# Splitting each expert row's low part between two engines, with the first row, the last rows and several waits rearranged

## The diff under test

The low part of every expert row from 1 to 127 is formed half by GpSimd (columns 0 to 511) and half by VectorE (512 to 1023); row 0 stays with GpSimd. Row 0 is copied while the queries are still being computed, and its product stands ahead of the first sub-key scores. The second pass takes the last four rows first (`out_row`), straight from `st`, so these make no trip to HBM. Products that need the low part of an activation (`rows`, and the gate product of the mixer) come last in their group and wait for it only there; the mixer's gate weights are split earlier. The rotary embedding uses two wide multiplications in place of four. GpSimd waits at two chunks (`pause`), until the rotary embedding and the norm before cross attention are through. Four further call sites of `rows` change as the one shown, and ScalarE's `turn_cols` as VectorE's.

```diff
-        if n < P and n % 2 == 0:
-            return s_ulg, n // 2 + 1
-        return s_ulv, n // 2 + 1 if n < P else P // 2 + n - P + 1
+        if n == 0:
+            return [(s_ulg, 1)]
+        return [(s_ulg, n + 1), (s_ulv, n)] if n < P else [(s_ulv, n)]
+    def out_row(i):
+        return (P - 4 + i) % P
...
                 if t == 0:
-                    e.wait_ge(ready[c][0], ready[c][1])
+                    e.wait_ge(ready[0], ready[2][c])
...
                     b = 2 * t + q
-                    for kk in range(2):
-                        w0 = kk * D + q * 512
-                        for m, (l, w) in enumerate(((H, wh), (H, wl), (L, wh))):
+                    for m, (l, w) in enumerate(((H, wh), (H, wl), (L, wh))):
+                        if b == 0 and m == 2:
+                            e.wait_ge(ready[1], ready[2][c])
+                        for kk in range(2):
+                            w0 = kk * D + q * 512
...
                 if t == 0 and kk == 0:
-                    e.wait_ge(ready[c][0], ready[c][1])
+                    e.wait_ge(ready[0], ready[2][c])
...
                 for m, (l, w) in enumerate(((H, wh), (H, wl), (L, wh))):
+                    if t == 0 and kk == 0 and m == 2:
+                        e.wait_ge(ready[1], ready[2][c])
...
                 yield
-            yield from rows(first("wo"), range(4), oH, oL, [(s_oL, c + 1) for c in range(4)],
+            yield from rows(first("wo"), range(4), oH, oL, (s_oH, s_oL, [c + 1 for c in range(4)]),
...
-        e.wait_ge(s_gwl, 2)
+        e.wait_ge(s_gwh, 1)
         e.wait_ge(s_mem, 7)
-        for k in range(KT):
-            gh, gl_ = (flat2(w[:, k, :, :])[:, 0:36] for w in (gwH, gwL))
-            e.matmul(ps[0][0:36, 0:S], gh, xH[:, k, :], start=k == 0, stop=False)
-            e.matmul(ps[0][0:36, 0:S], gh, xL[:, k, :], start=False, stop=False)
-            r = e.matmul(ps[0][0:36, 0:S], gl_, xH[:, k, :], start=False, stop=k == KT - 1)
+        for w, x in ((gwH, xH), (gwH, xL), (gwL, xH)):
+            if w is gwL:
+                e.wait_ge(s_gwl, 2)
+            for k in range(KT):
+                r = e.matmul(ps[0][0:36, 0:S], flat2(w[:, k, :, :])[:, 0:36], x[:, k, :],
+                             start=x is xH and w is gwH and k == 0, stop=w is gwL and k == KT - 1)
...
             b, wh, wl = 4 + i % 2, uH[i % US], uL[i % US]
-            sig, v = expert_low(i)
-            e.wait_ge(sig, v)
+            for sig, v in expert_low(i):
+                e.wait_ge(sig, v)
+            if i == 0:
+                e.wait_ge(s_qL, 5)
...
             p = plan[i]
-            if i < 8:
+            if 0 < i < 8:
...
             expert_in(i)
+            if i == 0:
+                sub_scores(0, 0)
...
             wh, wl = uH[(P + i) % US], uL[(P + i) % US]
-            sig, v = expert_low(P + i)
             e.wait_ge(s_gL, i + 1)
-            e.wait_ge(sig, v)
+            for sig, v in expert_low(P + i):
+                e.wait_ge(sig, v)
...
                 if b == 0:
-                    sig, v = expert_low(P + i)
                     e.wait_ge(s_gL, i + 1)
-                    e.wait_ge(sig, v)
+                    for sig, v in expert_low(P + i):
+                        e.wait_ge(sig, v)
...
-        turn_cols(win, T_WIN, xH, range(M[3], 8))
-        e.wait_ge(s_gw, 48)
-        e.wait_ge(s_gwl, 1)
-        e.activation(gwH[:, :, :, 0:4], gwt[:, :, :].rearrange("p k (g n) -> p k g n", g=2), ACT.Copy).then_inc(s_gwh, 1)
+        def gate_weights():
+            e.wait_ge(s_gw, 48)
+            e.wait_ge(s_gwl, 1)
+            e.activation(gwH[:, :, :, 0:4], gwt[:, :, :].rearrange("p k (g n) -> p k g n", g=2), ACT.Copy).then_inc(s_gwh, 1)
+        turn_cols(win, T_WIN, xH, range(M[3], 8), gate_weights)
...
+        def usplit(n):
+            if n >= 2 * P:
+                return
+            k = n % UR
+            e.wait_ge(s_u[k], 16 * (n // UR + 1))
+            if n < US - 1:
+                e.wait_ge(low(NCH - 1), LO[NCH - 1] + 1)
+            elif n == US - 1:
+                e.wait_ge(s_used, NCH - 2)
+            else:
+                sig, v = expert_used(n - US)
+                e.wait_ge(sig, v)
+            e.activation(uH[n % US][:, :], raw[k // 2][:, (k % 2) * UW:(k % 2) * UW + UW], ACT.Copy).then_inc(s_uh, 1)
...
                 split(pq + c + NS)
+            if c >= 6:
+                usplit(c - 6)
...
-        def usplit(n):
-            if n >= 2 * P:
-                return
-            k = n % UR
-            e.wait_ge(s_u[k], 16 * (n // UR + 1))
-            if n < US:
-                e.wait_ge(low(NCH - 1), LO[NCH - 1] + 1)
-                e.wait_ge(s_used, NCH - 1)
-            else:
-                sig, v = expert_used(n - US)
-                e.wait_ge(sig, v)
-            e.activation(uH[n % US][:, :], raw[k // 2][:, (k % 2) * UW:(k % 2) * UW + UW], ACT.Copy).then_inc(s_uh, 1)
...
-        for n in range(US - 1):
-            usplit(n)
...
                 gate_exp(plan[i - 1]["exp"])
-            if i < 8:
+            if 0 < i < 8:
...
                 gates(p["gates"])
-            if i == P - 1:
-                expert_act(0)
+            if i >= P - 2:
+                expert_act(i - P + 2)
             expert_in(i)
-        expert_act(1)
+            if i == 0:
+                sub_scores(0, 0)
...
                 x1, x2 = z[:, :, 0:8], z[:, :, 8:16]
-                c = const("cos")[:, j * P:j * P + 64].rearrange("p (g d) -> p g d", d=8)
-                s = const("sin")[:, j * P:j * P + 64].rearrange("p (g d) -> p g d", d=8)
-                r = [rot[:, i, :].rearrange("p (g d) -> p g d", d=8) for i in range(4)]
+                both = z[:, :, 0:16].rearrange("p g (a d) -> p g a d", d=8)
+                r = [rot[:, 2 * i:2 * i + 2, :].rearrange("p a (g d) -> p g a d", d=8) for i in range(2)]
...
                     e.wait_ge(s_rope, 2 * TURNED[w, q] + j)
-                for n, u, v in ((0, x1, c), (1, x2, s), (2, x2, c), (3, x1, s)):
-                    e.tensor_tensor(r[n], u, v, ALU.mult).then_inc(s_dv, 1)
+                for n, name in enumerate(("cos", "sin")):
+                    c = const(name)[:, j * P:j * P + 64].rearrange("p (g d) -> p g d", d=8)
+                    e.tensor_tensor(r[n], both, c.unsqueeze(2).broadcast_to([P, 8, 2, 8]), ALU.mult).then_inc(s_dv, 1)
...
                 e.wait_ge(s_dv, t)
-                e.tensor_tensor(x1, r[0], r[1], ALU.subtract)
-                e.tensor_tensor(x2, r[2], r[3], ALU.add).then_inc(s_rope, 1)
+                e.tensor_tensor(x1, r[0][:, :, 0, :], r[1][:, :, 1, :], ALU.subtract)
+                e.tensor_tensor(x2, r[0][:, :, 1, :], r[1][:, :, 0, :], ALU.add).then_inc(s_rope, 1)
...
-        def turn_cols(n, use, H, L):
+        def turn_cols(n, use, H, L, then=None):
             turn(use, H, L)
+            if then is not None:
+                then()
...
         split(win + 1)
-        turn_cols(win, T_WIN, xH, xL)
-        e.wait_ge(s_gwh, 1)
-        e.tensor_tensor(gwL[:, :, :, 0:4], gwt[:, :, :].rearrange("p k (g n) -> p k g n", g=2),
-                        gwH[:, :, :, 0:4].bitcast(F32), ALU.subtract).then_inc(s_gwl, 1)
+        def gate_weights():
+            e.wait_ge(s_gwh, 1)
+            e.tensor_tensor(gwL[:, :, :, 0:4], gwt[:, :, :].rearrange("p k (g n) -> p k g n", g=2),
+                            gwH[:, :, :, 0:4].bitcast(F32), ALU.subtract).then_inc(s_gwl, 1)
+        turn_cols(win, T_WIN, xH, xL, gate_weights)
...
                 yield
-            yield from take_rows(first("xo"), 4)
+            yield from take_rows(first("xo"), 3)
...
         def usplit(n):
-            if n >= 2 * P or (n < P and n % 2 == 0):
+            if n == 0 or n >= 2 * P:
...
             e.wait_ge(s_uh, n + 1)
-            e.tensor_tensor(uL[n % US][:, :], raw[k // 2][:, (k % 2) * UW:(k % 2) * UW + UW], uH[n % US][:, :].bitcast(F32), ALU.subtract).then_inc(s_ulv, 1)
+            if n == 1:
+                e.wait_ge(s_used, NCH - 1)
+            c0 = UW // 2 if n < P else 0
+            e.tensor_tensor(uL[n % US][:, c0:UW], raw[k // 2][:, (k % 2) * UW + c0:(k % 2) * UW + UW], uH[n % US][:, c0:UW].bitcast(F32), ALU.subtract).then_inc(s_ulv, 1)
...
             usplit(i + US - 1)
-            if i == P - 1:
-                expert_act(0)
+            if i >= P - 2:
+                expert_act(i - P + 2)
...
                 hots(p["hots"])
-        expert_act(1)
...
+        pause = {6: (s_rope, 4), first("xq") + 2: (s_nrm, 4 * RM_XQ + 4)}
...
                     continue
+                if n in pause:
+                    e.wait_ge(pause[n][0], pause[n][1])
...
             e.wait_ge(s_uh, n + 1)
-            for c0 in range(0, UW, PW):
+            for c0 in range(0, UW // 2 if n else UW, PW):
...
         def expert_gate(i):
-            e.wait_ge(s_rb[i % 4], 16 * (i // 4 + 1))
+            if i < 4:
+                e.wait_ge(s_ge, out_row(i) + 1)
+            else:
```

(43 more changed lines are left out.)

## What the kernel has to compute

```python
def diff_attention(...)      # rotary embedding on q and k, two softmaxes subtracted, @ attn_w_o
def memory_cross_attention(h, mem_n, wq, wkv, wo)
def peer_ffn(h, wq, subkeys, u, v):
    q = (xt @ wq).reshape(T, PEER_HEADS, 2, PEER_HALF)
    s = einsum('thpc,hpnc->thpn', q, subkeys)              # sub-key scores
    s_top, i_top = top_k(s, 16)
    best, pos = top_k(all 256 sums of pairs, 16)           # routes of 8 heads
    gates = softmax(best)
    ub, vb = u[experts], v[experts]                        # 128 x 128 experts
    act = gelu(einsum('cd,ced->ce', x, ub)) * gates
    return einsum('ce,ced->cd', act, vb)
return rms_norm_2(x, final_norm_g)
```

## Where the time went without the edit

| | before |
|---|---|
| time, median of 3 runs | 1710.15 us |
| profiled execution: time, span | 1713.52 us, 1712.1 us |
| TensorE (PE) busy, share of the span | 1672.8 us, 98% |
| VectorE (DVE) busy | 1065.1 us, 62% |
| ScalarE (ACT) busy | 853.2 us, 50% |
| GpSimd (POOL) busy | 562.1 us, 33% |
| granted TensorE clock, mean | 0.991 |
| share of TensorE in the chain that ended last | 86% |
| idle of TensorE before the gate product (L781), released by `gwL` | 1.3 us |
| idle of TensorE before the `wo` product of cross attention (L525), released by `aL` | 1.0 us |
| idle of TensorE before transposes (L441), released by `Og`, `QK`, `mL` | 3.9, 1.5, 1.4 us |

### Profiler output for the unedited kernel

How to read it: one execution, slowest core, us unless ns; L and a number is a source line. 1 busy time by engine, 2 the same in 40 slices (tenths; PEclk the granted TensorE clock), 3 DMA queues, 4 the chain that set the end, 5 groups by cost and what they waited for, 6 DMA issues and landing times.

```text
span 1712.1 us, 29520 instructions
## 1 busy us (share of the span) xinstructions
PE 1672.8 (98%) x11502; PEld 1525.9 (89%) x11502; DVE 1065.1 (62%) x1780; ACT 853.2 (50%) x1271; POOL 562.1 (33%) x727
## 2 busy tenths in 40 slices
PE   8989999999999999999999999999999999999998
PEld 6778999899899989887889999999999888888887
DVE  5566555476655547654154577999988565555555
ACT  5566445343544435565443444554555455544554
POOL 1666000030300014556602454545444432222221
PEclk9999999999999999999999999999999999999999
DMA  8334554554555555343344567666665677777775
GB/s 340 137 123 149 200 193 172 206 208 177 199 195 176 194 181 202 118 154 114 118 154 153 183 204 218 210 206 201 184 186 185 212 254 239 242 243 245 240 240 195
DMA packets 98220, 331.66 MB, mean 194 GB/s; under 512 B 10989, under 2 KB 44173, under 8 KB 79521
## 3 DMA queue, kind: packets, MB, share of 16 engines
q1 hardware_dynamic: 95760, 321.76, 55.9%
q0 software_dynamic: 2032, 6.89, 1.2%
q10 hardware_dynamic: 288, 1.11, 0.2%
HBM read 310.85 MB, written 18.87 MB: 193 GB/s over the span
## 4 chain that ended last, share of the span: by engine, by line
PE 86%; DVE 7%; ACT 3%; DMA 1%; issue 1%; POOL 1%; ACTq 0%; DVEq 0%; POOLq 0%
PE banks L1066 20%; PE banks L525 10%; PE banks L451 8%; PE banks L453 8%; PE banks L452 8%; PE banks L1031 6%; PE banks L1032 6%; PE banks L1033 6%; PE banks L479 3%; PE banks L1020 2%; PE banks L508 2%; DMA raw<-in_qkv 1%; PE banks L441 1%; DVE oA L2356 1%; POOL uL L2463 1%
## 5 line engine op out<-in xcount | busy, mean ns | idle before, releaser
L2426 POOL TENSOR_TENSOR wL<-raw,wH 128x256 fp32r<-128x256 f32 x320 | 243.0, 796 | 559.1 <-ACT wH L1102 559.0
L2206 DVE TENSOR_TENSOR uL<-raw,uH 128x1024 fp32r<-128x1024 f32 x192 | 237.0, 1234 | 212.4 <-ACT uH L1591 212.3
L1591 ACT ACTIVATE uH<-raw 128x1024 fp32r<-128x1024 f32 x256 | 270.2, 1056 | 164.2 <-PE banks L1066 164.2
L451 PE MATMUL banks<-xH,wH 128*128 128x256 f32 x1168 | 329.5, 282 | 0.0
L453 PE MATMUL banks<-xH,wL 128*128 128x256 f32 x1168 | 329.0, 282 | 0.0
L452 PE MATMUL banks<-xL,wH 128*128 128x256 f32 x1168 | 329.0, 282 | 0.0
L1675 DVE TENSOR_TENSOR wL<-raw,wH 128x2048 fp32r<-128x2048 f32 (+1 forms) x101 | 229.1, 2273 | 137.0 <-ACT wH L1102 137.0
L1102 ACT ACTIVATE wH<-raw 128x2048 fp32r<-128x2048 f32 (+1 forms) x152 | 267.9, 1772 | 75.8 <-PE banks L525 68.6
L1031 PE MATMUL banks<-xH,uH 128*128 128x256 f32 x1024 | 296.7, 290 | 5.1 <-POOL uL L2463 5.1
L2463 POOL TENSOR_TENSOR uL<-raw,uH 128x256 fp32r<-128x256 f32 x256 | 209.4, 848 | 279.2 <-ACT uH L1591 279.2
L1032 PE MATMUL banks<-xL,uH 128*128 128x256 f32 x1024 | 290.7, 284 | 0.0
(11 more groups left out here) (379 smaller groups left out, 2755.4 us busy)
## 6 DMA issues: line engine op xcount, KB each, us to landing
raw<-in_eu SPq DMA_DIRECT2D x128, 512.0 KB, 3.8
raw<-in_ev SPq DMA_DIRECT2D x128, 512.0 KB, 3.4
raw<-in_gu SPq DMA_DIRECT2D x44, 1024.0 KB, 4.8
raw<-in_dn SPq DMA_DIRECT2D x22, 1024.0 KB, 4.8
gelu_scratch<-st SPq DMA_DIRECT2D x128, 128.0 KB, 3.7
st<-gelu_scratch SPq DMA_DIRECT2D x128, 128.0 KB, 3.3
raw<-in_win SPq DMA_DIRECT2D x14, 1024.0 KB, 4.8
raw<-in_cin SPq DMA_DIRECT2D x12, 1024.0 KB, 4.7
```

The source lines that it names most:

```text
L451: e.matmul(o, wh[:, w0:w0 + P], H[:, k, :], start=k == 0, stop=False)
L1591: e.activation(uH[n % US][:, :], raw[k // 2][:, (k % 2) * UW:(k % 2) * UW + UW], ACT.Copy).then_inc(s_uh, 1)
L2206: e.tensor_tensor(uL[n % US][:, :], raw[k // 2][:, (k % 2) * UW:(k % 2) * UW + UW], uH[n % US][:, :].bitcast(F32), ALU.subtract).then_inc( ...
L2426: r = e.tensor_tensor(wL[n % NS][:, d], raw[n % NR][:, d], wH[n % NS][:, d].bitcast(F32), ALU.subtract)
```

## A guess before measuring

TensorE, busy 98% of the span, was taken to set the end; gains of some 14.5 us less 2 us for VectorE left about 12.5 us, giving 1697.5 us, between 1691 and 1706.

## Measured

New time over old: 0.9896, so faster.

The kernel after takes 1691.99 us (median of 4 runs, 1691.4 to 1693.14) against 1709.88 us in the runs of before that stood beside it: 17.9 us less, a ratio of 0.9896 with a 95% interval of 0.9879 to 0.9913. In a second set, on another occasion, it took 1693.45 against 1713.03 us, 0.9885 (0.9869 to 0.9902).

A forecast was written before the change was run, and what follows sets the result against it.

The forecast's parts named there:

- the waits at the experts' start: TensorE idle 3.95 us at 905 to 930 and 2.64 us at 1000 to 1030; 5.1 us waiting on GpSimd's low part.
- Row 0: At 905 to 930 us, row 0 copied during the queries: about 3.5 us of idle time and 1.5 us of clock won.
- The halves: At 1000 to 1030 us, low parts ready some 1.7 us sooner: about 2.5 us of idle time and 1 us of clock won.
- less 2 us for VectorE: VectorE, nearly full at 1150 to 1212 us: two halves cost perhaps 0.1 us more than one whole; 2 us taken off.
- The path to a slower kernel: Rows from 1030 to 1240: halves of 0.9 us, TensorE waits for VectorE, about 20 us lost, 1716 us; slower: chance 0.06.
- Between the passes: Between the two expert passes, 2.15 us idle, mostly on `gL`; reading the last four rows in place removes about 2 us.
- the small waits and their clock: Smaller waits: 1 us each won at the gate product and cross attention, about 2 us in the attention.

## Afterwards

### Why the prediction was right, and where it was too small

The main cause: TensorE set the time, the change took away several short waits of it, and behind several of them its work had also gone on at a lower clock. Between the two traces TensorE's idle time fell by 10.7 us (39.3 to 28.6) and the busy time of its unchanged 11502 matmuls by 9.6 us (1672.8 to 1663.2), with the mean granted clock up from 0.991 to 0.997. (The medians differ by 17.9 us and not by 20.3, so the clock's share of them is nearer 7, by estimate.) The clock rose to 1.00 where the waits went: from 0.86 over 25 us at the start of the experts, from 0.94 over 30 us at expert rows 24 to 30, and from 0.85 over 23 us about the norm before the queries, deficits (the missing share times the length) of 3.5, 1.8 and 3.5 us. About half of the gain lies at the start of the experts: with the early row 0 and the halved low parts alone in the old kernel it took 1703.62 us against 1713.03, with the whole change 1693.45.

- **The direction and the place.** The forecast, 1697.5 us with a range of 1691 to 1706, named the waits at the experts' start as the largest gain. Measured: 1691.99 us, with the largest gain there. Direction and place were right; the size was not, 12.5 us forecast and 17.9 measured, and the time lies only 1 us inside the range. In the traces every part but the gate product won more than its term.
- **Row 0.** Copying the first expert row during the queries and multiplying it ahead of the first sub-key scores was forecast to win 5 us, 3.5 of idle time and 1.5 of clock. The traces differ by 6.6 us between the norm before the queries and row 1. With row 0 alone put back the kernel took 1699.03 us, and its trace lost 5.2 us there, with a clock of 0.93 in place of 0.86 before. Moving row 0 did this and not the halves: with halves and the old place of row 0 TensorE was busy 21.07 of 25 us at the start, with the new place and whole rows 25.00.
- **The halves.** Forming each row's low part half on GpSimd and half on VectorE was forecast to win 3.5 us at the later waits, less 2 us for VectorE. Measured: 4.1 won at rows 24 to 30 and 1.7 lost at rows 80 to 88. With each row's low part whole on one engine again both went back, and the kernel took 1694.94 us, no difference that the times resolve. A half on VectorE was put at 0.6 us and took 0.80 on average: 0.68 where no piece of GpSimd's low parts overlapped it in time, 0.82 where one did (111 of 127). So two halves cost VectorE some 0.4 us more than one whole row, and not 0.1. The path to a slower kernel, with halves of 0.9 us over some 33 pairs of rows and 20 us of extra work for VectorE, was thus most of the way there in its condition (0.82 us on average from row 32 to 96) but not in its price: over these rows VectorE's busy time rose from 197.3 to 201.0 us, where it had stood idle for 9.7 of 207 us before. TensorE waited for VectorE only twice, 1.6 us in all.
- **Between the passes.** Forecast: 2 us for taking the last four rows of the second pass first. The traces differ by 3.0 us there. The wait of 2.1 us on `gL` is gone, and TensorE is busy 25.00 of 25 us there in place of 22.85. With the two expert parts alone in the old kernel the wait stayed (2.0 us); no run undoes this part alone.
- **The mis-sized term: the small waits and their clock.** Forecast: 4 us, 1 each for the gate product and cross attention, 2 for the attention, with nothing for the clock behind them. Measured: nothing for the gate product, whose wait of 1.3 us turned into one of 1.4 us on GpSimd's low part of a weight; 3.2 us in the attention; and 4.6 us about cross attention. There the wait that the forecast meant, 1.0 us on `aL`, did shrink, to 0.2 us on `aH`. But the forecast overlooked that VectorE's split of the first query weights (2.29 us) moved from ahead of the last additions to behind the norm before the queries. With that one line put back TensorE's wait grew by 1.7 us, the clock in the stretch fell from 1.00 to 0.85, and the trace lost 2.7 us (good to about 1 us). In the whole forecast the clock gave back 2.5 us; by TensorE's busy time in the two traces it gave 9.6.
- **What stays open.** Part of the gain about cross attention lies from 790 to 808 us, at a clock of 0.81 before and 0.91 after (deficits of 3.4 and 1.6 us), although the waits there grew from 2.8 to 3.6 us. In the run with each low part whole on one engine, where nothing differs up to there, the clock was 0.81 again and 1.1 us less was won. So that part may come out otherwise from one execution to the next. Of the attention's 3.2 us, GpSimd's pause during the rotary steps gives 1.35: without the pauses the stretch from the first transpose of `QK` to the first one of `Og` lasted 55.8 us, against 54.5 in the five traces of the new attention and 57.0 in the two of the old one. The other 1.2 of that stretch is left for the wide multiplications, which weren't tried alone, and 0.65 was there ahead of it, within what executions of the same code differ by. Without the pauses the kernel took 1693.92 us, no difference that the times resolve.

### What to carry to other kernels

Where TensorE is busy 98% of the span, list its waits one by one, and price each at its idle time plus the loss that the granted clock shows in the stretch behind it; here the second was nearly as large as the first (9.6 against 10.7 us in the two traces). A wait at the seam of two stages is cured by work that is ready anyway (row 0 ahead of the scores, the last rows first), which adds no work; splitting a step between two engines shortens its latency but makes both take part in every row, and costs where one of them is full. And a change of one line deserves its own price: a split of 2.29 us moved out of the way of a norm was worth about 2.7 us.

### What the runs showed of the hardware

VectorE and GpSimd slow each other where both read pairs of operands from SBUF. A rotary piece on VectorE took 0.77 us beside GpSimd's split and 0.22 alone; a half of 512 columns took 0.67 us at least, 0.68 on average where no piece of GpSimd's low parts overlapped it and 0.82 where one did; and GpSimd's pieces went from 848 to 974 ns with the halves and back to 849 with whole rows. The Trainium skill says in "SBUF — State Buffer" (section "SBUF: two separate sides") that the two engines share a pair of ports that one instruction holds to its end while the other waits. The traces agree: a short VectorE piece of 0.22 us then lasts 0.77 us, about as long as one of GpSimd's beside it (0.73 us).

Not expected was how long such a wait can be. The first piece of the norm before cross attention stands in the chain of the kernel after as

```profile
792.96 2.89 DVE xn L1738
```

while GpSimd went through its split of the next weights without a break (timeline of the kernel after, GpSimd, 788 to 800 us):

```profile
787.63 7.66 POOL L2457 TENSOR_TENSOR wL<-raw,wH 128x256 fp32r<-128x256 f32 x11
```

GpSimd's pieces there start 0.70 us apart, so the first piece of VectorE lasted as long as four of them. The three pieces behind it took 0.74 us each, when GpSimd was through. That first piece set TensorE's longest wait (3.6 us) in the kernel after. The change need not be what made it long: with the old attention and cross attention, it took 1.16 us beside GpSimd in the trace of the kernel before and 2.57 us in the one of the old kernel with the two expert parts, and in all six traces of the new code there 2.9 us. Why it fell out short once, the traces don't show.
